# Prompt attention of a hybrid MLA step: rotary scores of two heads issued next to each other

## The diff under test

The 32 steps are numbered anew: a round of eight steps holds two heads, and steps s and s + 1 (s even) are the same query block of the two. `step_of(s)` gives head and block. PE issues the scores of such a pair together: the two nope products, then the two rotary products, the first in rows 0 to 63 and the second in rows 64 to 127, into neighbouring banks (s + e) % 4. The other engines keep taking one step after the other. Since eight steps pass before both heads are complete, the values of a round's two heads are issued in the second and third step of the next round, and the transposed probabilities of both need room at once: pt is laid out as ten blocks for the even head and six for the odd, and the last four blocks of the odd head go into acc. So acc is cleared behind the attention and no longer ahead of it. `scaled_first` and `turned_first` get new conditions, and at the end turn_key(1) moves behind the values of the last head.

```
+        def step_of(s):
+            return 2 * (s // PAIR) + s % 2, s % PAIR // 2
+        def turned_probs(h, i):
+            if h % 2 and i == QT - 1:
+                return acc[:, 0:QT * P]
+            o = (h % 2 * QT * (QT + 1) // 2 + i * (i + 1) // 2) * P
+            return pt[:].rearrange("p j q -> p (j q)")[:, o:o + (i + 1) * P]
...
             def values(h):
-                pe.wait_ge(pt_made, 4 * h + 4)
+                pe.wait_ge(pt_made, PAIR * (h // 2) + PAIR - 1 + h % 2)
...
+            def scores(s):
+                h0, i = step_of(s)
+                c0, nk = DEC + i * P, (i + 1) * P
+                for e in range(2):
+                    if s >= 4:
+                        pe.wait_ge(exp_made, s + e - 3)
+                    nc.tensor.matmul(ps[:, (s + e) % 4, 0:nk], q_n[:, h0 + e, c0:c0 + P], k_n[:, h0 + e, 0:nk],
+                                     start=True, stop=False)
+                for e in range(2):
+                    r = slice(ROPE * e, ROPE * (e + 1))
+                    nc.tensor.matmul(ps[:, (s + e) % 4, 0:nk], q_r[r, h0 // 2, c0:c0 + P], k_r[r, h0 // 2, 0:nk],
+                                     start=False, stop=True).then_inc(scores_made, 1)
...
-                if s >= 6 and (s - 6) % 4 == 0:
-                    values((s - 6) // 4)
+                if s < QT * H and s % 2 == 0:
+                    scores(s)
+                if s >= PAIR and s % PAIR in (1, 2):
+                    values(2 * (s // PAIR - 1) + s % PAIR - 1)
                 if 2 <= s < QT * H + 2:
                     turn(s - 2)
...
-                elif s == QT * H + 1:
+                elif s == QT * H + 2:
                     pe.wait_ge(o_lo_made, H - 1)
                     turn_key(1)
...
-                turned_first = s % QT == 1 and s > 2
+                turned_first = s % PAIR in (0, 1) and s > 2
...
-                scaled_first = s % QT == QT - 1
+                scaled_first = s % PAIR >= PAIR - 2
...
+            head_lo(dve, H - 2)
             key(1)
             head_lo(dve, H - 1)
+            nc.vector.memset(acc[:], 0.0).then_inc(acc_cleared, 1)
...
-            nc.vector.memset(acc[:], 0.0).then_inc(acc_cleared, 1)
```

More of the change, by code:

```diff
@@ L1733, in absorb_dve @@
                                               ALU.add))
+        PAIR = 2 * QT
+        def step_of(s):
[5 more added lines that the diff above has]
+            return pt[:].rearrange("p j q -> p (j q)")[:, o:o + (i + 1) * P]
         def probs(s, c0, c1):
@@ L1749, in values @@
                         mm = nc.tensor.matmul(ps[:, 6 + h % 2, i * P:(i + 1) * P], v[:, j, h * VD:(h + 1) * VD],
-                                              pt[:, j, i * P:(i + 1) * P], start=(j == 0), stop=(j == i))
+                                              turned_probs(h, i)[:, j * P:(j + 1) * P], start=(j == 0), stop=(j == i))
                 mm.then_inc(o_made, 1)
             def turn(s):
-                i = s % QT
+                h, i = step_of(s)
                 if s == 0:
@@ L1764, in prompt_pe @@
             pe.wait_ge(job_read, J_END)
-            for s in range(QT * H + 3):
[L1766 to L1775, removed]
-                if s >= 6 and (s - 6) % 4 == 0:
-                    values((s - 6) // 4)
+            def scores(s):
[10 more added lines that the diff above has]
+                                     start=False, stop=True).then_inc(scores_made, 1)
+            for s in range(QT * H + 3):
+                if s < QT * H and s % 2 == 0:
+                    scores(s)
+                if s >= PAIR and s % PAIR in (1, 2):
+                    values(2 * (s // PAIR - 1) + s % PAIR - 1)
                 if 2 <= s < QT * H + 2:
@@ L1791, in exp @@
             def exp(s):
-                h, i = s // QT, s % QT
+                h, i = step_of(s)
                 nk = (i + 1) * P
@@ L1796, in exp @@
                     act.wait_ge(p_turned, s - 2)
-                nc.scalar.activation(probs(s, 0, nk), ps[:, i, 0:nk], ACT.Exp, bias=nb[:, s:s + 1],
+                nc.scalar.activation(probs(s, 0, nk), ps[:, s % 4, 0:nk], ACT.Exp, bias=nb[:, s:s + 1],
                                      scale=qs[:, i, h:h + 1], accum_out=sums[:, s:s + 1]).then_inc(exp_made, 1)
@@ L1801, in keep @@
                 act.wait_ge(p_turned, e + 1)
[L1802 to L1806, removed]
+                h, i = step_of(e)
+                if i == 0 and h >= 2:
+                    act.wait_ge(o_made, h - 1)
+                nc.scalar.copy(turned_probs(h, i), ps[:, 4 + e % 2, 0:(i + 1) * P]).then_inc(pt_made, 1)
             for s in range(QT * H + 3):
-                turned_first = s % QT == 1 and s > 2
+                turned_first = s % PAIR in (0, 1) and s > 2
                 if turned_first and s - 2 < QT * H:
@@ L1815, in prompt_act @@
                     keep(s - 2)
-                if s >= 7 and (s - 7) % 4 == 0:
-                    head_hi(act, (s - 7) // 4)
+                if s >= PAIR and s % PAIR in (2, 3):
+                    head_hi(act, 2 * (s // PAIR - 1) + s % PAIR - 2)
                 if s == QT * H - 3:
@@ L1834, in scale @@
             def scale(e):
-                nk = (e % QT + 1) * P
+                nk = (step_of(e)[1] + 1) * P
                 dve.wait_ge(exp_made, e + 1)
@@ L1844, in prompt_dve @@
                 if s < QT * H:
-                    h, i = s // QT, s % QT
-                    nk = (i + 1) * P
+                    h, i = step_of(s)
+                    nk, o = (i + 1) * P, s % 4
                     dve.wait_ge(scores_made, s + 1)
-                    step.link(nc.vector.tensor_tensor(ps[:, i, i * P:nk], ps[:, i, i * P:nk], causal[:], ALU.add))
-                    step.link(nc.vector.tensor_reduce(mxp[:, s:s + 1], ps[:, i, 0:nk], AX.X, ALU.max))
+                    step.link(nc.vector.tensor_tensor(ps[:, o, i * P:nk], ps[:, o, i * P:nk], causal[:], ALU.add))
+                    step.link(nc.vector.tensor_reduce(mxp[:, s:s + 1], ps[:, o, 0:nk], AX.X, ALU.max))
                     nc.vector.scalar_tensor_tensor(out=nb[:, s:s + 1], in0=mxp[:, s:s + 1], scalar=-1.0,
@@ L1859, in prompt_dve @@
                     key(0)
-                if s >= 8 and s % 4 == 0:
-                    head_lo(dve, s // 4 - 2)
+                if s >= PAIR and s % PAIR in (3, 4):
+                    head_lo(dve, 2 * (s // PAIR - 1) + s % PAIR - 3)
+            head_lo(dve, H - 2)
             key(1)
             head_lo(dve, H - 1)
+            nc.vector.memset(acc[:], 0.0).then_inc(acc_cleared, 1)
         AHEAD, O_DEC = 2, 6
```

## The computation

```
def attend_block(args):
    qb, blk = args
    sc = jnp.einsum('bqhd,bkhd->bhqk', qb, k).astype(jnp.float32) * ATTN_SCALE
    qpos = blk * Q_BLOCK + jnp.arange(Q_BLOCK, dtype=jnp.int32)
    sc = jnp.where(kpos[None, :] <= qpos[:, None], sc, -jnp.inf)
    p = jax.nn.softmax(sc, axis=-1).astype(v.dtype)
    return jnp.einsum('bhqk,bkhd->bqhd', p, v)
```

## Baseline

| | |
|---|---|
| median of 3 runs | 2432.8 us (2429.61 to 2435.83) |
| span of the profiled execution | 2426.2 us (no other time of it is known) |
| PE busy over the span | 2371.8 us, 98% |
| DVE busy over the span | 1543.2 us, 64% |
| ACT busy over the span | 987.8 us, 41% |
| chain of work that ended last | PE 89%, DVE 6%, issue 2%, ACT 2% |
| mean granted TensorE clock | 0.992 of full |

### One profiled run, no edit

How to read it: one execution, slowest core, us unless ns; L and a number is a source line. 1 busy time by engine, 2 the same in 40 slices (tenths; PEclk the granted TensorE clock), 3 DMA queues, 4 the chain that set the end, 5 groups by cost and what they waited for, 6 DMA issues and landing times.

```text
span 2426.2 us, 47136 instructions
## 1 busy us (share of the span) xinstructions
PE 2371.8 (98%) x18561; PEld 2307.0 (95%) x18561; DVE 1543.2 (64%) x2361; ACT 987.8 (41%) x1926; POOL 344.5 (14%) x226
## 2 busy tenths in 40 slices
PE   7999999999999999999999999999999999999998
PEld 7999999875999999989999999999999999999998
DVE  7855865555555555547865767864765666874773
ACT  5422433464455555534432434432433224432431
POOL 1412410000000000000312410312310000331320
PEclk9999999999999999999999999999999999999999
DMA  4324324210211111203323323323333332323332
GB/s 125 104 82 118 88 85 126 90 37 26 62 34 50 47 46 44 62 10 87 97 89 111 94 84 102 96 83 109 98 88 104 88 90 87 94 85 115 89 88 79
DMA packets 373257, 199.76 MB, mean 82 GB/s; under 512 B 31680, under 2 KB 369686, under 8 KB 373064
## 3 DMA queue, kind: packets, MB, share of 16 engines
q1 hardware_dynamic: 372884, 197.03, 28.1%
q10 hardware_dynamic: 180, 0.11, 0.0%
HBM read 194.27 MB, written 2.87 MB: 81 GB/s over the span
## 4 chain that ended last, share of the span: by engine, by line
PE 89%; DVE 6%; issue 2%; ACT 2%; DMA 0%; SPq 0%; ACTq 0%; DVEq 0%; POOL 0%; POOLq 0%
PE ps L1960 16%; PE ps L412 15%; PE ps L416 14%; PE ps L414 14%; PE ps L733 7%; PE ps L734 7%; PE ps L735 7%; PE ps L1886 1%; PE ps L1749 1%; PE ps L1774 1%; PE ps L1898 1%; ACT sq L2244 1%; PE ps L1889 1%; PE ps L1773 1%; DVE mix_lo L680 0%
## 5 line engine op out<-in xcount | busy, mean ns | idle before, releaser
L401 DVE TENSOR_TENSOR w_lo<-raw,w_hi 128x512 fp32r<-128x512 f32 (+2 forms) x200 | 202.9, 1014 | 346.1 <-ACT w_hi L395 341.0
L395 ACT CAST w_hi<-raw 128x512 fp32r<-128x512 f32 (+2 forms) x200 | 174.0, 870 | 466.7 <-PE ps L416 413.1
L412 PE MATMUL ps<-g_hi,w_hi 128*128 128x260 f32 x1408 | 284.5, 284 | 0.3
L416 PE MATMUL ps<-g_hi,w_lo 128*128 128x260 f32 x1408 | 283.7, 283 | 0.0
L414 PE MATMUL ps<-g_lo,w_hi 128*128 128x260 f32 x1408 | 283.4, 283 | 0.0
L629 POOL TENSOR_TENSOR wsum<-raw 128x512 f32<-128x512 f32 x52 | 73.4, 1411 | 1206.2 <-DMA raw<-in_w_ffn_up 869.3
L412 PE MATMUL ps<-h_hi,w_hi 128*128 128x260 f32 x1168 | 236.9, 284 | 5.1 <-DVE h_lo L2596 2.2
L416 PE MATMUL ps<-h_hi,w_lo 128*128 128x260 f32 x1168 | 235.5, 283 | 0.0
L414 PE MATMUL ps<-h_lo,w_hi 128*128 128x260 f32 x1168 | 235.4, 283 | 0.0
L2007 ACT ACTIVATE ksq<-ps 128x384 f32<-128x384 f32 (+1 forms) x384 | 146.8, 456 | 196.6 <-PE ps L1960 196.6
L412 PEld LDWEIGHTS ps<-g_hi,w_hi 128*128 128x128 f32 x1408 | 216.9, 188 | 1.1 <-issue 1.1
(11 more groups left out here) (416 smaller groups left out, 5989.1 us busy)
## 6 DMA issues: line engine op xcount, KB each, us to landing
raw<-in_w_ffn_gate SPq DMA_DIRECT2D x88, 512.0 KB, 3.9
raw<-in_w_ffn_up SPq DMA_DIRECT2D x88, 512.0 KB, 4.4
raw<-in_w_ffn_down SPq DMA_DIRECT2D x64, 448.0 KB, 3.8
raw<-in_w_ffn_down SPq DMA_DIRECT2D x64, 256.0 KB, 2.7
cache<-in_cache_latent SPq DMA_DIRECT2D x128, 128.0 KB, 2.0
raw<-in_w_conv_in SPq DMA_DIRECT2D x24, 512.0 KB, 3.8
raw<-in_w_o_attn SPq DMA_DIRECT2D x8, 512.0 KB, 4.2
cache<-in_cache_krope SPq DMA_DIRECT2D x128, 32.0 KB, 1.8
```

What stands on the lines that cost most here:

```text
L395: nc.scalar.copy(w_hi[:, un.half, 0:n] if dst is None else dst, src).then_inc(unit_hi_made, 1)
L401: nc.vector.tensor_tensor(w_lo[:, un.half, 0:n], src, w_hi[:, un.half, 0:n], ALU.subtract).then_inc(unit_lo_made, 1)
L412: nc.tensor.matmul(o[b], hi, mh[:, x0 + b * HALF:x0 + (b + 1) * HALF], start=start, stop=False)
L416: mm = nc.tensor.matmul(o[b], lo, mh[:, x0 + b * HALF:x0 + (b + 1) * HALF], start=False, stop=stop)
```

## Forecast, written ahead of the run

PE was taken to bind prompt attention, DVE and ACT just keeping ahead. Rounds 3.5, end 0.5 and clock 3.4 sum to 7.4 us: span 2433.6, or 2440.2 us with the 6.6 from span to median; range 2435 to 2445.

## Timing with the edit

New time over old: 1.0033, so close to no change.

The changed kernel takes 2442.46 us (median of 15 runs, 2439.09 to 2445.93), the kernel before 2435.79 us beside it (15 runs, 2425.07 to 2437.78). The ratio of the runs is 1.0033, with a 95% interval of 1.0025 to 1.0042 (the two medians alone give 1.0027): slower by 0.33%, just over the 0.3% that the prediction took for what can be told from no change. The profiled execution has a span of 2439.8 us, and PE's busy time went from 2371.8 to 2368.5 us (97% of the span).

What follows compares the result with a forecast made beforehand.

Steps and rivals of the forecast that it cites:

- What PE saves: Prompt attention: grouping two heads' products by kind removes 3.4 us of PE work per two heads, 13.5 us in all.
- Halves in turn: Rival: a pair's two rotary products run one after the other, not side by side; 9.1 us slower, 2441.9 us; chance 0.2.
- The waits: PE waits for DVE and ACT at three places of a round, losing 5.3 us there against 3.4 given back.
- A: PE waits 1.5 us ahead of transposes before the four-block pair; step 11's scaling stands behind step 12's bias on DVE.
- B: PE waits 1.3 us ahead of step 14's transposes, for its chain from scores through exponential to scaling.
- C: PE waits 2.5 us ahead of head 2's values, for step 14's copy, which ACT makes behind step 15's exponential.
- The round: Values of head 0 to values of head 2: 19.93 us against 19.06, a loss of 3.5 us in four rounds.
- The faster rival: Head 2's values do not wait at C: step 14's copy gets ahead, or the chain is shorter; about 2426 us, chance 0.06.
- The clock: Waits at B and C bring two more falls to 1.2 GHz: 3.4 us, between 0 and 5.1.
- my last rival: More clock falls than three, or falls that last: over 2445 us; chance 0.08.
- The end: Stage's end: ACT's copy and cast for tile 1's key transposes precede head 7's cast; 0.5 us added, between 0 and 1.0.
- From span to median: The kernel before's median lies 6.6 us above its profiled span; the same distance was taken for the changed kernel.

## Afterwards

### Why the prediction was right, and where it was not

The time (2442.46 for 2440.2 us) lies in the range and the mechanism held, but that it came so close is in part luck, by this account:

- **What PE saves: right.** The 512-wide pair was to save 0.21 x 4 + 0.32 = 1.16 us; two heads apart took 4.12 and grouped 2.87, 1.25 less. Halves in turn, that rival, is out: 1.06 us for the two rotary products, against 1.9; one alone takes 1.05 (559.22 to 560.27, apart). The Trainium skill (TensorE: Matmul & The Clock Gate, Part 3, The mechanism) has matmuls start and end strictly in program order. Read pass by pass, as the prediction read it, only one pass would overlap and the two would take 1.05 + 0.42, some 1.5 us; the row and the starts in pairs disagree with that.
- **The waits: right.** A, B and C were to be 1.5, 1.3 and 2.5, and are 1.26, 1.26 and 2.23, with the releasers named. The round was to be 19.93 us, and is 19.88 where the clock is full (the kernel with filled waits). That the waits outweigh the saving shows best in the pair of orders: 3.25 us a round gained by the pairing where nothing waits, nothing where it does.
- **The faster rival** needed step 14's copy ahead of step 15's exponential. ACT's rows show it behind, so the values did wait. The one line of DVE's order, which lets that exponential start earlier, took 1.55 us off C and, with shorter falls, 8.4 us off the median.
- **The clock: the mis-sized term.** I took two more falls of 3.4 us, for 3.4 us in all. There were three, of 6.8, 3.4 and 6.8 us, with 13.8 us of PE work in them, half of which is 6.9 us; the filled waits measured 6.6, above the bound of 5.1 that I had given the term. The place was right, the number and length not. With the fall at key 0 there were four in the stage, so what my last rival named came true, without its time of over 2445. The Trainium skill (TensorE: Matmul & The Clock Gate, A second HAM failure mode) describes such falls behind short gaps of idling, and the three rows at 0.50 agree.
- **The end: about right.** Of the 12.1 us that the stage grew from the first profile, 6.6 are the falls and 4 x 0.82 = 3.3 the rounds at full clock. Of the 2.2 left, the products of key 0, in a fall twice as long, take 1.0 (5.52 for 4.56), which I had at nothing; the wait for head 7's cast grew by 0.45 (1.85 for 1.40), where I gave the end 0.5. Some 0.8 lie elsewhere in the stage, and no run separates them.
- **From span to median: wrong, and it hid the clock's error.** I carried the 6.6 us between the profile's span and the median over to the changed kernel. Some 1.9 of it stands between span and time of every run that lists both (2435.6 and 2437.54 in one). For the rest the record has the fall at the stage's start that two of three profiles of the kernel before show and most of its runs seem to carry, worth 7.3 us in full; the changed kernel's profile has full clock there until 542.61, and its median is 2.7 above its span. Against those two profiles its stage is only 4.8 us longer (99.0 to 94.2). So two misses of opposite sign nearly cancel: the change costs 12.1 us in the stage where 7.4 was forecast, 4.7 more; the distance from span to median is 2.7 where 6.6 was taken, 3.9 less; the rest of the span is 1.5 longer. Together they leave the 2.3 by which the forecast was missed. The mechanism earned the direction and the waits; the closeness of the time is luck.
- **What I had not seen:** grouping by kind isn't only a saving with waits behind it. It also makes the first head's scores later, by 0.5 us at 512 columns (2.97 against 2.44), and the chain to the values starts from them. So the pair apart, which costs PE more, was no slower.

That the fall at the start appears in the kernel before and not in the changed one is seen in two of three profiles and in one; why, is open. Nine of the changed kernel's fifteen runs list a mean clock of 0.987 or 0.988, under the 0.990 of its profiled one, so most of them seem to have run longer at half clock than the trace read here; where, no trace shows.

### What to carry to other kernels

Grouping matmuls by kind shortens PE's work and makes the first result of the group later; before doing so, follow the chain from that first result through the other engines to the next work of PE, and reorder that work so that something stands in every wait (here the same pairing was worth nothing to a round in one order and 3.25 us in another). Look at the granted clock in each stretch with a wait, and profile the kernel before more than once: a fall in one execution and not in the next was here as large as the whole effect. When a gain is expected on a busy engine, check first whether its busy time or a wait ends last.

### What was unexpected of the hardware

The clock's falls did not all last 3.4 or 6.8 us. In two profiles of the kernel before it stayed at 0.50 for 20.5 us with PE busy in every one of them, and with the rotary products apart for 13.65 us, again with PE always busy:

```profile
526.45:540.10 13.65, 13.65 (x25) 5.56 (x24) 6.90 (x26) 4.68 (x16) 0.00 (x0) 0.50 0.21 61
```

Before each, PE waited only 0.59 us for the first scores, as it did in the profiles without such a fall. In the kernel before the clock came back behind the first values, in the other within a rotary product at 540.10. With three 512-wide products ahead of the stage it was 1.00 in the profile taken, as in one profile without them. What keeps it down beside busy rows isn't settled by these runs.
